# Output projection in four token blocks instead of two, with the transposes of the next block between its column groups

## What was changed

The two passes of 1024 tokens become four of 512. There are two tiles `mixedT2` of half the size, used in turn. The transposes of the first block stand ahead of the passes; those of each later block are put, one tile of 128 tokens at a time, behind column groups 1, 3, 5 and 7 of the pass before it. The staging of the results holds one column group per buffer.

```diff
--- before.py
+++ after.py
@@ -1134,31 +1134,39 @@
         AR.top = persist_top
         gate_bc = AR.alloc([128, D])
         S.dma("sp", gate_bc, gate_d[0:1, :].to_broadcast([128, D]), writes=["gate_bc"])
-        mixedT = AR.alloc([128, 32, 1024], BF16)
+        mixedT2 = [AR.alloc([128, 32, 512], BF16) for _ in range(2)]
         mld = [AR.alloc([128, D // 2]) for _ in range(2)]
         wobf = [AR.alloc([128, 32, 512], BF16) for _ in range(2)]
         wstg = [AR.alloc([128, 4, 512]) for _ in range(2)]
         dstg = [AR.alloc([128, 4, 512]) for _ in range(2)]
         wq = [0]
-        for tb in range(2):
-            for tt in range(8):
-                r0 = tb * 1024 + tt * 128
-                for hf in range(2):
-                    S.dma("sp", mld[hf], mixed[r0:r0 + 128, hf * 2048:(hf + 1) * 2048], writes=["mld%d" % hf])
-                for g in range(8):
-                    b = nb()
-                    ml = mld[g // 4]
-                    mln = "mld%d" % (g // 4)
-                    for j in range(4):
-                        kc = g * 4 + j
-                        S.pe(lambda e, b=b, j=j, kc=kc, ml=ml: e.transpose(out=PS(b, j * 128, (j + 1) * 128), in_=ml[:, (kc % 16) * 128:(kc % 16 + 1) * 128],
-                                                                            identity=ident), reads=[mln, "cst"], writes=[PB(b)])
-                    dst = mixedT[:, g * 4:g * 4 + 4, tt * 128:(tt + 1) * 128]
-                    src_ = lambda b=b: PS(b).rearrange("p (a t) -> p a t", a=4)
-                    if g % 2 == 0:
-                        S.act(lambda e, dst=dst, src_=src_: e.copy(out=dst, in_=src_()), writes=["mixedT", PB(b)])
-                    else:
-                        S.dve(lambda e, dst=dst, src_=src_: e.tensor_copy(out=dst, in_=src_()), writes=["mixedT", PB(b)])
+
+        def build_tile(tb, tt):
+            mt = mixedT2[tb % 2]
+            mtn = "mixedT%d" % (tb % 2)
+            r0 = tb * 512 + tt * 128
+            for hf in range(2):
+                S.dma("sp", mld[hf], mixed[r0:r0 + 128, hf * 2048:(hf + 1) * 2048], writes=["mld%d" % hf])
+            for g in range(8):
+                b = nb()
+                ml = mld[g // 4]
+                mln = "mld%d" % (g // 4)
+                for j in range(4):
+                    kc = g * 4 + j
+                    S.pe(lambda e, b=b, j=j, kc=kc, ml=ml: e.transpose(out=PS(b, j * 128, (j + 1) * 128), in_=ml[:, (kc % 16) * 128:(kc % 16 + 1) * 128],
+                                                                        identity=ident), reads=[mln, "cst"], writes=[PB(b)])
+                dst = mt[:, g * 4:g * 4 + 4, tt * 128:(tt + 1) * 128]
+                src_ = lambda b=b: PS(b).rearrange("p (a t) -> p a t", a=4)
+                if g % 2 == 0:
+                    S.act(lambda e, dst=dst, src_=src_: e.copy(out=dst, in_=src_()), writes=[mtn, PB(b)])
+                else:
+                    S.dve(lambda e, dst=dst, src_=src_: e.tensor_copy(out=dst, in_=src_()), writes=[mtn, PB(b)])
+
+        for tt in range(4):
+            build_tile(0, tt)
+        for tb in range(4):
+            mt = mixedT2[tb % 2]
+            mtn = "mixedT%d" % (tb % 2)
             for cg in range(8):
                 s = cg % 2
                 for q in range(8):
@@ -1171,21 +1179,21 @@
                         S.act(lambda e, ws=ws, dstw=dstw: e.copy(out=dstw, in_=ws), reads=[wsn], writes=["wobf_%d_%d" % (s, q)])
                     else:
                         S.dve(lambda e, ws=ws, dstw=dstw: e.tensor_copy(out=dstw, in_=ws), reads=[wsn], writes=["wobf_%d_%d" % (s, q)])
-                for tt in range(8):
-                    dg = dstg[tt // 4]
-                    dgn = "dstg%d" % (tt // 4)
+                dg = dstg[s]
+                dgn = "dstg%d" % s
+                for tt in range(4):
                     b = nb()
                     for kc in range(32):
-                        S.pe(lambda e, b=b, kc=kc, tt=tt, s=s: e.matmul(PS(b), lhsT=mixedT[:, kc, tt * 128:(tt + 1) * 128],
-                                                                        rhs=wobf[s][:, kc, :], start=(kc == 0), stop=(kc == 31)),
-                             reads=["mixedT", "wobf_%d_%d" % (s, kc // 4)], writes=[PB(b)])
-                    S.dve(lambda e, b=b, tt=tt, dg=dg, cg=cg: e.tensor_tensor(out=dg[:, tt % 4, :], in0=PS(b),
+                        S.pe(lambda e, b=b, kc=kc, tt=tt, s=s, mt=mt: e.matmul(PS(b), lhsT=mt[:, kc, tt * 128:(tt + 1) * 128],
+                                                                               rhs=wobf[s][:, kc, :], start=(kc == 0), stop=(kc == 31)),
+                             reads=[mtn, "wobf_%d_%d" % (s, kc // 4)], writes=[PB(b)])
+                    S.dve(lambda e, b=b, tt=tt, dg=dg, cg=cg: e.tensor_tensor(out=dg[:, tt, :], in0=PS(b),
                                                                              in1=gate_bc[:, cg * 512:(cg + 1) * 512], op=ALU.mult),
                           reads=["gate_bc"], writes=[dgn, PB(b)])
-                    if tt % 4 == 3:
-                        r1 = tb * 1024 + (tt // 4) * 512
-                        S.dma("pool", delta[r1:r1 + 512, cg * 512:(cg + 1) * 512].rearrange("(tt p) c -> p tt c", p=128), dg,
-                              reads=[dgn], writes=["delta"])
+                S.dma("pool", delta[tb * 512:(tb + 1) * 512, cg * 512:(cg + 1) * 512].rearrange("(tt p) c -> p tt c", p=128), dg,
+                      reads=[dgn], writes=["delta"])
+                if tb + 1 < 4 and cg % 2 == 1:
+                    build_tile(tb + 1, cg // 2)
         S.barrier(bar[:, 0:1])
         AR.top = persist_top
         fnwb = AR.alloc([128, D])
```

## The computation

```python
u = _rms_norm(h, norm_w[l]) * (1.0 + scale) + shift
out, _ = _mixer(u, ...)
...
    # in _mixer: (tokens, 4096) @ (4096, 4096)
    mixed = jnp.concatenate([o_ret, o_gdn], axis=-1).astype(u.dtype)
    return mixed @ w_out, (...)
...
h = h + gate * out
y_sample = _rms_norm(h, final_norm_w)
```

## Where the time went without the edit

| | |
|---|---|
| time, two runs | 12210.83 and 12419.86 us (median 12315.34) |
| the profiled execution | 12203.62 us, its span 12202.1 us on the slowest core |
| spans of the eight cores | 12140.0 to 12202.1 us |
| busy share of the span | PE 76%, PEld 45%, DVE 35%, ACT 24%, POOL 12% |
| chain that ended last, by engine | PE 64%, DVE 12%, DMA 8%, ACT 6% |
| HBM read / written | 1020.45 MB / 369.64 MB |

### One profiled run, no edit

One profiled execution on the slowest core, in us unless ns is written; L12 is line 12 of the kernel. 1 busy time (PEld: TensorE's weight loads), 2 busy tenths in 40 slices (PEclk: granted clock), 3 DMA queues, 4 the chain that ended last, 5 costly groups with the idle time before them and its releaser, 6 DMA issues.

```text
span 12202.1 us, 175463 instructions; the slowest of 8 cores (12140.0 to 12202.1 us)
## 1 busy us (share of the span) xinstructions
PE 9306.5 (76%) x50832; PEld 5532.7 (45%) x50832; DVE 4211.9 (35%) x6637; ACT 2981.2 (24%) x5307; POOL 1436.3 (12%) x1277
## 2 busy tenths in 40 slices
PE   9966999999999996455455488888677677577770
PEld 2223444444444443222233477777676676333330
DVE  0022000000000003666575166666556656211114
ACT  0032000000000002344443344444333333101002
POOL 0000000000000000000222022222233333000000
PEclk9967999999999997666777688888787888788885
DMA  8853333333333332232223711111212211444439
GB/s 280 284 177 104 114 114 114 111 113 112 114 114 114 114 114 84 107 109 102 79 91 114 200 40 53 50 50 36 73 55 62 67 59 47 155 135 159 132 123 320
DMA packets 951773, 1401.39 MB, mean 115 GB/s; under 512 B 154276, under 2 KB 781348, under 8 KB 876580
## 3 DMA queue, kind: packets, MB, share of 16 engines
q1 hardware_dynamic: 794200, 1020.51, 27.8%
q0 software_dynamic: 52944, 302.54, 6.4%
q10 hardware_dynamic: 103680, 67.11, 1.8%
HBM read 1020.45 MB, written 369.64 MB: 114 GB/s over the span
## 4 chain that ended last, share of the span: by engine, by line
PE 64%; DVE 12%; DMA 8%; ACT 6%; issue 6%; POOL 2%; DVEq 1%; ACTq 0%; SPq 0%; POOLq 0%
PE pst L436 30%; PE pst L1179 7%; PE pst L351 5%; PE pst L921 3%; PE pst L974 3%; PE pst L966 3%; DMA arena<-w_out 3%; PE pst L937 3%; PE pst L735 2%; PE pst L980 2%; PE pst L927 2%; DVE arena L1043 1%; DVE arena L1013 1%; DVE arena L874 1%; ACT arena L1026 1%
## 5 line engine op out<-in xcount | busy, mean ns | idle before, releaser
L436 PE MATMUL pst<-arena 128*128 128x512 bf16 x16512 | 3607.2, 379 | 33.8 <-DVE arena L431 33.8
L436 PEld LDWEIGHTS pst<-arena 128*128 128x128 bf16 x16512 | 1617.2, 98 | 2023.7 <-issue 37.6
L431 DVE CAST arena<-arena 128x4096 bf16<-128x4096 f32 x129 | 295.0, 2287 | 3274.5 <-PE pst L436 3253.4
L1179 PE MATMUL pst<-arena 128*128 128x512 bf16 x4096 | 991.9, 402 | 272.7 <-DVE arena L1173 168.3
L441 ACT COPY arena<-pst 128x512 f32<-128x512 f32 (+1 forms) x516 | 303.2, 588 | 3325.4 <-PE pst L436 3271.5
L1179 PEld LDWEIGHTS pst<-arena 128*128 128x128 bf16 x4096 | 407.2, 101 | 856.9 <-issue 419.2
L351 PE MATMUL pst<-arena 128*1 128x512 f32 x1536 | 668.1, 596 | 18.1 <-DMA arena<-w_ada 17.2
L130 POOL DMA_DIRECT2D projT<-arena x129 | 68.9, 534 | 4625.7 <-ACT arena L441 3478.6
L735 PE MATMUL pst<-arena 128*128 128x256 bf16 x1920 | 310.4, 340 | 242.6 <-DVE arena L725 242.6
L921 PE MATMUL pst<-arena 128*128 128x128 f32 x3072 | 415.6, 283 | 25.8 <-POOL arena L912 16.3
L982 DVE TENSOR_TENSOR arena<-pst,arena 128x512 f32<-128x512 f32 x384 | 265.8, 692 | 476.8 <-PE pst L974 469.1
(11 more groups left out here) (206 smaller groups left out, 12051.0 us busy)
## 6 DMA issues: line engine op xcount, KB each, us to landing
arena<-w_in SPq DMA_DIRECT2D x128, 2048.0 KB, 15.3
arena<-w_ada SPq DMA_DIRECT2D x96, 2048.0 KB, 10.4
projT<-arena POOLq DMA_DIRECT2D x128, 1024.0 KB, 11.5
arena<-w_out SPq DMA_DIRECT2D x128, 1024.0 KB, 6.5
arena<-x SPq DMA_DIRECT2D x32, 2048.0 KB, 15.9
arena<-projT SPq DMA_DIRECT2D x32, 2048.0 KB, 7.8
arena<-projT SPq DMA_DIRECT2D x64, 1024.0 KB, 6.3
arena<-gk_tok SPq DMA_DIRECT2D x32, 1024.0 KB, 8.3
```

Source lines behind the costliest of these rows:

```text
L431: S.dve(lambda e, s=s, ncol=ncol: e.tensor_copy(out=wbf[s][:, :, 0:ncol], in_=w32[s][:, :, 0:ncol]), reads=["w32_%d" % s], writes=["wbf_%d ...
L436: S.pe(lambda e, s=s, kc=kc, tb=tb, b=b, ncol=ncol: e.matmul(PS(b, p1=ncol), lhsT=wbf[s][:, kc, 0:ncol], rhs=uT[:, kc, tb * 512:(tb + 1) * ...
L1179: S.pe(lambda e, b=b, kc=kc, tt=tt, s=s: e.matmul(PS(b), lhsT=mixedT[:, kc, tt * 128:(tt + 1) * 128], rhs=wobf[s][:, kc, :], start=(kc == ...
```

## Measured

Change in run time: +2.9%.

The changed kernel is slower: the ratio to the kernel before is 1.0293, 95% interval [1.0229, 1.0358]. The median of all 11 runs is 12769.28 us (12556.57 to 13165.88), that of ten runs of the kernel before 12382.21 us. The profiled execution took 12556.57 us, its span 12555.0 us, 352.9 us more than before.

The account below looks back on a forecast made before the run. The prediction took the tensor engine to be bound by the start of each output-projection column group. 12204 us plus 368 for sixteen added starts, transposes net zero, gave about 12575 us, slower by 3%, range 12480 to 12690.

Parts of the forecast that it names:

- The bound: At each output-projection group start, vector weight casts queue behind the previous group's evictions; only three of eight loads run ahead.
- The size of the starts: Output projection: a start with its first tile takes 30 us; each added one costs 23, sixteen cost 368 us.
- The transposes: Transposes: 166 us standing alone before; afterwards 58 for the first four tiles plus 108 for the other twelve, net zero.
- The rival: Group starts cost only 25.3 us (293 added in all), twelve interleaved tiles vanish (-108): 12390 us, within 2%, chance 0.13.
- the base: Whole kernel: 12204 us taken as the time before the change, to which 368 us were added.

## Looking back

### Why the prediction was right on the direction and the size, and wrong on the time

**The main cause.** Each block of tokens needs the whole weight matrix, so four blocks instead of two load and cast it twice as often, and the tensor engine waits at the start of each of 32 column groups instead of 16. The products with their waits went from 1264.6 to 1674.9 us; the idle time in that went from 272.7 to 562.8. Leaving out the loads and casts of two of the four blocks, with everything else of the change in place, brought the kernel to 0.9983 [0.9968, 0.9998] of the time before. That is shown.

**The bound.** The prediction said that the stage is bound by the start of each column group, where weight casts on the vector engine wait in program order behind the evictions of the group before, so that loads cannot run ahead. Right for the kernel as it stands. All weight casts were moved to the scalar engine and, in exchange, the evictions of the transposes to the vector engine, with loads, passes and buffers as they were. In the kernel before, that took the idle time in front of the products from 272.7 to 33.0 us; off the changed kernel it took 454.9 us. The Trainium skill, page "Perfetto Trace Analysis", section Optimization Strategy, says of a gap that keeps repeating that it can mean too few buffers. In the kernel before the gap went with the order while the buffers stayed two; whether more buffers would have closed it too, no run here shows.

**The size of the starts.** Sixteen added starts at 23 us each were to cost 368 us; the products with their waits grew by 410.3. With four blocks but each block's transposes ahead of its own pass they grew by 385; the transposes between the groups add the other 25. By the forecast's own reckoning (1674.9 us over 32 groups, less three tiles of 7.0 us) a start takes 31.3 us on average where 30 were forecast.

**The transposes.** They were forecast to net zero, from 166 us to 58 + 108. Measured at the transposes themselves they fell from 190.4 to 124.9 us, and the 25 us by which they lengthen the starts come on top, so they gained some 40 us. The forecast had 8 to 10 us for each of the twelve tiles between the groups, from 5.4 us for 32 transposes, the mean of the kernel before; in the changed kernel's chain 32 of them took 3.65 us there.

**How much was luck.** The starts without the transposes cost 17 us more than the 368 forecast, the transposes 40 less than the zero forecast. These two errors partly offset, so that the two terms together are +344.8 us and the spans differ by 352.9. The mechanism was right; that the sum came so close is in part luck.

**The rival.** Starts of 25.3 us and interleaved tiles that vanish in them were to give 12390 us. The starts were longer than that, 31.3 us on average, and the interleaving gained only about 32 us by the rows, 57.7 on the transposes less 25.5 on the starts.

**What failed.** The step that failed is the base: "Sum: 12204 + 368". The change in time was right, 3% forecast against 2.9% measured, and the profiled execution at 12556.57 us lies in the range of 12480 to 12690. The measured median, 12769.28 us, lies 79 us above it. 12204 was the time of one execution, the profiled one, while the two times of before, 12210.83 and 12419.86 us, already lay 209 us apart; ten runs of before then gave a median of 12382.21, 178 us above the base. The medians differ by 387 us (ratio 1.031): on the median of before, the forecast 368 would have given 12750, within 20 us of what was measured. A range for the median had to carry that spread, and this one carried only the doubt about the change.

**What the prediction left out.** It priced the loads by their exposed starts alone and did not ask what their number would cost if they did run ahead. With the casts moved in both kernels, the four-block kernel still took 197 us more than the two-block one (12094.89 against 11897.49, the latter a single run, without an interval), more than half of the 352.9 us that the change cost as it is. There the DMA engines had a share of 0.82 to 0.84 and moved 268 to 271 GB/s, and a group took 37.4 us where four tiles of products take 28. An estimate: a group moves 8 MB of weights, 1 MB of results and on average 0.75 MB of `mixed`, which at the 328 to 330 GB/s of the last stage would take some 31 us, already more than the products. So part of the price is the traffic itself. The rest lies with the two staging buffers and the two weight tiles, or with something else; more of either was not tried, and that stays open.

### What to carry to other kernels

Smaller blocks of the operand that stays put mean more passes over the one that streams: before the blocks are cut, count the passes and price one by the wait that each load shows in the chain, not by the engine that looks idle; then ask what the added bytes cost if the loads do run ahead. A load runs ahead only as far as the slowest consumer of its staging buffer lets it, and on an engine that takes its work in program order that consumer can stand behind the evictions of the group before; ask for each cast what precedes it on its own engine. When the times given for a kernel differ by 2%, a forecast of its median needs a median as its base and that spread in its range, however sure the difference is.

### What was not expected of the hardware

With the weight casts moved in the two-block kernel, the tensor engine had no gap for 300 us on core 5 and the granted clock was 1.00, the 2.4 GHz level, all through; before the move it was 0.80 to 0.88 in the stretches of products, and 0.75 to 0.78 with four blocks. The difference lies in the group starts: in the two starts of the changed kernel's chain, while the products waited for one weight piece after another, it was 0.57 (11265 to 11290 us) and 0.58 (11317 to 11343), near the 1.2 GHz level. The gaps are therefore paid twice: products with no gap around them took 218.9 ns each (256 in 56.03 us, in a block without loads, at a granted clock of 1.00), while those that ran one weight piece at a time in a group start took some 0.46 us (four in 1.86 us, at 11289.96 in the changed kernel's chain). The busy time of the same 4096 products follows: 908.9 us where the waits of the starts were gone, 991.9 with 16 starts, 1112.1 with 32 (1106.1 in the four-block kernel without interleaving, whose records are complete). No run here separates the clock's part in that.

The landing time of the 1 MB loads hardly changed with load on the queues: the median over all of them was 6.5 us in the kernel before (DMA share 0.35 to 0.47 in its stretches of products), 6.1 us in the changed kernel (0.55 to 0.59) and 6.5 us in the changed kernel with the casts moved (0.82 to 0.84).
